# Two trunk layers on eight cores: six pairs of key buffers, a new order at each couple boundary, and a rebuilt norm and state loop in the second layer

### Which function is being tuned?

```python
h = rmsnorm(x, norm_g[0]) * (1 + scale) + shift
u, gb, gc, zc, r, k, v, zw = split(h @ w_in)              # layer 1
o_conv = silu(zc) * gb * short_conv(gc * u)
kk = heads(k * k_k);  kk = kk / max(sqrt(sum(kk * kk)), 1e-12)   # per head of 64
k_mod = k * (1 + (iclr - 1) * k_a)
o = wkv7_scan(r, decay, k_mod, kk, iclr, v, s0)           # both directions, summed
gn = (o - mean(o)) * rsqrt(var(o) + eps) * ln_w + ln_b    # per head
o_wkv = (gn + bonus) * silu(zw)
x = x + gate * (concat(o_conv, o_wkv) @ w_out)

h = rmsnorm(x, norm_g[1]) * (1 + scale) + shift
q, k, v, zg = split(h @ w_in2)                            # layer 2
o = gla_chunk_scan(q, k, v, g, s0)                        # both directions, summed
o = o * rsqrt(mean(o * o) + eps) * g_norm * silu(zg)
x = x + gate * (o @ w_out2)
y = rmsnorm(x, final_g)
```

### What does the change do?

It touches each couple's boundary, stage `w4`, the second layer's norm, and both GLA loops; the front and the 34 recurrence steps keep their instructions and order.

- **Key buffers.** `KTS` becomes six sets of two buffers; the clamp writes over the square. `kt0` waits on `kkf` of six blocks earlier. `GST` has two halves, `BVG` two buffers, `XNB` four.
- **Boundary order.** `KRO` writes out PE's order: keys with the `kk` sums threaded in, then receptances. Values are projected ahead of the gate part. ACT, DVE and POOL get new lists to match; POOL's `pool_gn` is split into `pool_bv` and `pool_gsc`.
- **Second layer's norm.** `NTN` has eight buffers; POOL makes blocks 0, 3, 6, DVE blocks 1, 2, 4, 5, 7.
- **GLA loops.** The scaling of the state moves from ACT (60 copies of 128x256) to POOL (15 of 128x1024). In the lower loop `o` comes ahead of the units, and norm, `yt` and transposes of a chunk are done in its own iteration.

```diff
-    KTS = [[T512[0][:], T512[1][:], T512[2][:]], [E[:, 4096 + 512 * k:4608 + 512 * k] for k in range(3)]]
+    KTS = [(T512[2 * k][:], T512[2 * k + 1][:]) for k in range(2)] + [(ef(a, 512), ef(a + 512, 512)) for a in (2048, 3072, 4096, 5120)]
...
-    BVG = E[:, 7936:8960]
-    XNB = [eb(a, 512).rearrange("p (k a v) -> p k a v", k=8, a=2) for a in (8960, 7168)]
+    BVG = [E[:, 7936:8960], E[:, 10240:11264]]
+    XNB = [eb(a, 512).rearrange("p (k a v) -> p k a v", k=8, a=2) for a in (8960, 7168, 12544, 13056)]
...
-    NTN = [ef(14080, 512), ef(14592, 512)]
+    NTN = [T512[k][:] for k in range(4)] + [ef(8192 + 512 * k, 512) for k in range(4)]
...
+    KRO = [('k', 0, 0), ('k', 0, 1), ('k', 0, 2), ('k', 0, 3), ('kk', 0, 0), ('k', 1, 0), ('kk', 0, 1), ('k', 1, 1), ('kk', 0, 2), ('k', 1, 2),
+           ('kk', 0, 3), ('k', 1, 3), ('kk', 1, 0), ('r', 0, 0), ('kk', 1, 1), ('r', 0, 1), ('kk', 1, 2), ('r', 0, 2), ('kk', 1, 3), ('r', 0, 3)] + [('r', 1, t) for t in range(4)]
+    KBANK = {u: RB[n % 6] for n, u in enumerate(KRO)}
...
+        for kind, p, t4 in KRO:
+            bank = KBANK[kind, p, t4]
+            if kind == 'kk':
                 i = 4 * p + t4
                 pe.wait_ge('act', 'kt1', c, i)
...
+            pe_proj_v(pe, c)
             pe_end(pe, c - 1) if c else None
-            pe_proj_v(pe, c)
...
+            gsq = (lambda t4: act_gn_sq(act, c - 1, t4)) if c else (lambda t4: None)
+            grs = (lambda t4: act_gn_rs(act, c - 1, t4)) if c else (lambda t4: None)
+            gsq(0)
             for i in range(8):
                 act_copy_k(act, c, i)
+                act_kt1(act, c, i - 1) if i else None
+                act_norm_kk(act, c, i - 5) if i >= 5 else None
+                grs(0) if i == 1 else gsq(1) if i == 3 else grs(1) if i == 6 else None
+            act_kt1(act, c, 7)
+            act_norm_kk(act, c, 3)
             for i in range(8):
-                act_kt1(act, c, i)
                 act_copy_r(act, c, i)
-                act_norm_kk(act, c, i - 1) if i else None
-                if c:
-                    act_gn_sq(act, c - 1, i // 2) if i % 2 == 0 else act_gn_rs(act, c - 1, i // 2)
-            act_norm_kk(act, c, 7)
+                act_norm_kk(act, c, i + 4) if i < 4 else None
+                if i == 4:
+                    gsq(3)
+                    grs(3)
+                gsq(2) if i == 1 else grs(2) if i == 2 else None
+            act_v(act, c)
             act_end(act, c - 1) if c else None
-            act_v(act, c)
             act_gate(act, c, 0)
...
+            ga = (lambda t4: dve_gn_a(dve, c - 1, t4)) if c else (lambda t4: None)
+            gb_ = (lambda t4: dve_gn_b(dve, c - 1, t4)) if c else (lambda t4: None)
+            ga(0)
+            for i in range(3):
+                dve_kt0(dve, c, i)
+            gb_(0)
+            for i in range(3, 8):
+                dve_kt0(dve, c, i)
+                dve_kt2(dve, c, i - 4) if i >= 4 else None
+                ga(1) if i == 5 else None
+            gb_(1)
+            dve_kt2(dve, c, 4)
+            dve_kt2(dve, c, 5)
+            ga(2)
+            dve_kt2(dve, c, 6)
+            dve_kt2(dve, c, 7)
+            gb_(2)
+            ga(3)
+            gb_(3)
             dve_v(dve, c)
+            for i in range(8) if c else ():
+                dve_wy(dve, c - 1, i)
...
+            bv(0)
+            gsc(0)
+            bv(1)
             for i in range(8):
                 pool_kkf(pool, c, i)
-                if c and i % 2 == 1:
-                    pool_gn(pool, c - 1, i // 2)
+                gsc(1) if i == 2 else None
+                bv(2) if i == 4 else None
+                gsc(2) if i == 5 else None
+            bv(3)
+            gsc(3)
...
+    NDA, NPD = (1, 2, 4, 5, 7), (0, 3, 6)
+
     def dve_norm1(dve, t4):
         dve.wait_ge('act', 'rstd1', t4)
-        for c in range(8):
-            if c % 2:
-                if t4 or c > 1:
-                    dve.wait_ge('act', 'nh1', t4 if c > 1 else t4 - 1, c - 2 if c > 1 else 7)
-                tt(dve, NTN[1], X[:, c, tsl[t4]], RSTD[t4 % 2], ALU.mult).then_inc(*dve.tick('nt1', t4, c))
-            else:
-                dve.wait_ge('pool', 'nt1', t4, c)
-                ts2(dve, HT[:, c, tsl[t4]], NTN[0], G1[:, 1, c:c + 1], MOD[:, 1, c:c + 1], ALU.mult, ALU.add).then_inc(*dve.tick('nh1', t4, c))
+        for n, c in enumerate(NDA):
+            if t4:
+                dve.wait_ge('act', 'nh1', t4 - 1, c)
+            tt(dve, NTN[c], X[:, c, tsl[t4]], RSTD[t4 % 2], ALU.mult).then_inc(*dve.tick('nt1', t4, c))
+            if n in (1, 3, 4):
+                e = NPD[{1: 0, 3: 1, 4: 2}[n]]
+                dve.wait_ge('pool', 'nt1', t4, e)
+                ts2(dve, HT[:, e, tsl[t4]], NTN[e], G1[:, 1, e:e + 1], MOD[:, 1, e:e + 1], ALU.mult, ALU.add).then_inc(*dve.tick('nh1', t4, e))
...
+    def pool_sb(pool, z, c):
 
         m = c if z == 0 else 15 - c
         if z == 0 and c == 0:
-            act.wait_ge('dma', 'sg', 0)
-            act.wait_ge('pool', 'ft1')
+            pool.wait_ge('dma', 'sg', 0)
+            pool.wait_ge('pool', 'ft1')
         else:
-            act.wait_ge('pool', 'gff', LASTP(z, (c - 1 + z) // 4))
+            pool.wait_ge('dve', 'gd', z, c + (1 if z else -1), 3)
+            pool.wait_ge('pool', 'gff', LASTP(z, (c - 1 + z) // 4))
         if m >= 2:
-            act.wait_ge('pe', 'go', *((0, m - 2) if m < 10 else (1, 17 - m)))
+            pool.wait_ge('pe', 'go', *((0, m - 2) if m < 10 else (1, 17 - m)))
         else:
-            wait_x_read(act)
-        for h in range(4):
-            if z or c:
-                act.wait_ge('dve', 'gd', z, c + (1 if z else -1), h)
-            acopy(act, SBG[m % 2][:, hv(h)], DG[z][:, hv(h)], fidx(z, c, h)).then_inc(*act.tick('gsb', z, c, h))
+            wait_x_read(pool)
+        h4 = lambda ap: ap.rearrange("p (h v) -> p h v", h=4)
+        tt(pool, h4(SBG[m % 2]), h4(DG[z]), bass.AP(FT, 36 + 4 * c if z else 4 * c, [[132, 128], [1, 4], [0, 256]]), ALU.mult).then_inc(*pool.tick('gsb', z, c))
...
+            pe_o(pe, 1, c)
             for u in UB[i][0:2]:
                 pe_unit(pe, u)
-            pe_o(pe, 1, c)
-            pe_gtr(pe, c + 1, 0) if i else None
+            pe_ta(pe, 20 + i) if i < 4 else None
             for u in UB[i][2:4]:
                 pe_unit(pe, u)
-            pe_gtr(pe, c + 1, 1) if i else None
-            pe_ta(pe, 20 + i) if i < 4 else None
+            pe_gtr(pe, c, 0)
+            pe_gtr(pe, c, 1)
...
+            act_gsq(act, c)
+            act_grs(act, c)
             for u in UB[i][0:2]:
                 ev_unit(act, u)
-            act_gsq(act, c)
-            act_yev(act, c + 1, 0) if i else None
+            act_kt(act, 20 + i) if i < 4 else None
             for u in UB[i][2:4]:
                 ev_unit(act, u)
-            act_yev(act, c + 1, 1) if i else None
-            act_grs(act, c)
-            act_kt(act, 20 + i) if i < 4 else None
+            act_yev(act, c, 0)
+            act_yev(act, c, 1)
...
-            dve_yt(dve, c + 1) if i else None
             dve_cs(dve, 20 + i) if i < 4 else None
             dve_os(dve, c)
             dve_grd(dve, c)
             dve_k(dve, 20 + i) if i < 4 else None
+            ou = [u for u in UB[i] if u[0] == 'o']
+            for u in ou[:1]:
+                dve_x3(dve, u)
+            dve_yt(dve, c)
             dve_att(dve, 20 + i) if i < 4 else None
-            for u in UB[i]:
-                dve_x3(dve, u) if u[0] == 'o' else None
-        dve_yt(dve, 0)
+            for u in ou[1:]:
...
+        pool_sb(pool, 0, 0)
         for i in range(8):
             n = 8 + 2 * i if i < 4 else 12 + i
             if i == 0:
                 pool.wait_ge('pe', 'u', ('q', 1, 3))
                 pool.h.dma_start(out=eb(6144, 2048), in_=d_ovz[2]).then_inc(*pool.landing('wz0', 'z', 0))
+            pool_sb(pool, 0, i + 1) if i < 7 else None
+            pool_gout(pool, i) if i % 2 else None
             pool_prep(pool, n)
-            pool_gout(pool, i) if i % 2 else None
             pool_prep(pool, n + 1) if i < 4 else None
         pool.wait_ge('pe', 'u', ('v', 8, 1))
         pool.h.dma_start(out=ow(0, 4096), in_=d_owout).then_inc(*pool.landing('wout', 'owo'))
-        for i in range(4):
-            pool_prep(pool, 20 + i)
+        pool_sb(pool, 1, 7)
+        for i in range(7):
+            pool_prep(pool, 20 + i) if i < 4 else None
+            pool_sb(pool, 1, 6 - i)```

Three places of the order, written as kernel line, operation, output and inputs, repetitions.

The first is PE at the second couple's boundary, before: `T_1,CF` and `E,CF` are the `kk` sums, the others r projections.

```order
991 L273 MATMUL ps<-HT,G 128x512 x72
992 L273 MATMUL ps<-T_1,CF 128x512
993 L273 MATMUL ps<-HT,G 128x512 x8
994 L273 MATMUL ps<-E,CF 128x512
995 L273 MATMUL ps<-HT,G 128x512 x8
996 L273 MATMUL ps<-T_1,CF 128x512
997 L273 MATMUL ps<-HT,G 128x512 x8
```

(22 more changed lines are left out.)

178 lines of the change are left out of this document (66 added, 112 removed).

### Where does the old version spend its time?

The page is one execution under the profiler, slowest core; times in us unless marked ns, Lnnn a source line. Parts: engine busy times, 40 slices in busy tenths (PEclk is TensorE's granted clock), DMA queues, the critical chain, the costliest instruction groups (busy, mean ns, idle before and its releaser), DMA issues.

```text
span 2508.1 us, 88103 instructions; the slowest of 8 cores (2493.9 to 2508.1 us)
## 1 busy us (share of the span) xinstructions
PE 1784.1 (71%) x35222; PEld 1187.3 (47%) x35304; DVE 1464.6 (58%) x3023; ACT 1238.1 (49%) x2554; POOL 988.2 (39%) x1383
## 2 busy tenths in 40 slices
PE   1599998577777557677665677756777768598656
PEld 0244443366664246566344566624666643244322
DVE  1576542377773557776346677544677765447445
ACT  2422212467664346665335676433666633457653
POOL 0433321466551346554226665223555531313200
PEclk9899999778787867877786787777678779799877
DMA  9265442010000002000000100000000035301402
GB/s 263 84 151 134 73 119 78 2 30 9 8 8 8 4 7 37 6 8 13 3 5 13 31 8 8 12 0 5 6 15 8 8 70 191 67 23 29 126 18 76
DMA packets 40834, 110.61 MB, mean 44 GB/s; under 512 B 4304, under 2 KB 10960, under 8 KB 37232
## 3 DMA queue, kind: packets, MB, share of 16 engines
q1 hardware_dynamic: 28288, 73.90, 9.0%
q0 software_dynamic: 12144, 31.07, 7.5%
HBM read 110.85 MB, written 25.17 MB: 54 GB/s over the span
## 4 chain that ended last, share of the span: by engine, by line
PE 49%; issue 13%; ACT 12%; DVE 12%; POOL 10%; DMA 2%; DVEq 0%; ACTq 0%; SPq 0%; POOLq 0%
PE ps L273 49%; POOL E L287 6%; ACT E L277 5%; DVE E L287 3%; DVE E L290 2%; DMA E<-ada 2%; POOL G L287 2%; DVE G L287 1%; DVE T L1577 1%; ACT E L919 1%; POOL T L287 1%; ACT E L920 1%; POOL FT L287 1%; DVE HT L281 1%; DVE T L284 0%
## 5 line engine op out<-in xcount | busy, mean ns | idle before, releaser
L273 PE MATMUL ps<-E 64*64 64x64 bf16 (+1 forms) x22592 | 754.1, 219 | 282.0 <-ACT E L277 110.3
L273 PEld LDWEIGHTS ps<-E 64*64 64x64 bf16 x22592 | 661.0, 129 | 372.0 <-issue 363.8
L277 ACT ACTIVATE E<-ps 128x512 bf16<-128x512 f32 (+2 forms) x1088 | 534.8, 520 | 470.2 <-PE ps L273 457.1
L287 POOL TENSOR_TENSOR E<-G,E 128x256 f32<-128x256 bf16 (+2 forms) x288 | 257.5, 894 | 461.6 <-ACT E L908 306.0
L287 DVE TENSOR_TENSOR E<-ps,E 128x256 bf16<-128x256 f32 (+1 forms) x704 | 302.9, 443 | 138.3 <-PE ps L273 125.6
L287 DVE TENSOR_TENSOR E<-ps,CB 128x512 bf16<-128x512 f32 (+1 forms) x400 | 229.3, 600 | 175.5 <-PE ps L273 174.6
L273 PE MATMUL ps<-G,E 64*64 64x64 bf16 (+1 forms) x3544 | 293.9, 229 | 35.9 <-DVE BON L1112 13.5
L273 PE MATMUL ps<-HT,E 128*128 128x512 bf16 x1189 | 270.1, 385 | 34.8 <-ACT E L277 12.2
L273 PEld LDWEIGHTS ps<-G,E 64*64 64x64 bf16 (+1 forms) x3544 | 203.6, 126 | 65.6 <-issue 53.5
L273 PE MATMUL ps<-HT,G 128*128 128x512 bf16 x803 | 212.7, 416 | 20.6 <-ACT E L880 17.6
L273 PEld LDWEIGHTS ps<-HT,E 128*128 128x128 bf16 x1216 | 119.4, 99 | 180.4 <-issue 45.4
(11 more groups left out here) (172 smaller groups left out, 2642.3 us busy)
## 6 DMA issues: line engine op xcount, KB each, us to landing
...
G<-x SPq DMA_DIRECT2D x8, 1024.0 KB, 10.7
E<-ewout POOLq DMA_DIRECT2D x2, 2048.0 KB, 17.3
...
```

The costliest lines, as they stand in the source:

```text
L273: return pe.h.matmul(out, lhsT, rhs, start=start, stop=stop)
L277: return act.h.activation(out=out, in_=in_, func=ACT.Copy)
L287: return e.h.tensor_tensor(out=out, in0=a, in1=b, op=op)
```

### How fast was the old version?

| what | before |
| --- | --- |
| median of 3 runs | 2520.31 us (2519.47 to 2559.83) |
| the profiled execution, its own time | 2509.64 us |
| its span, slowest core (core 2) | 2508.1 us |
| spans of the 8 cores | 2493.9 to 2508.1 us |
| TensorE busy | 1784.1 us, 71% of the span |
| VectorE, ScalarE, GpSimd busy | 58%, 49%, 39% |

### What was predicted before the run?

With no engine full at the later boundaries, the order of the lists was taken to set their time; terms -10 - 88 - 3 - 8 + 12 - 22 = -119 us took the median from 2520.31 to 2401, range 2350 to 2465.

### What happened to the run time?

Change in run time: -4.0%.

The change takes the kernel from 2520.16 to **2417.48 us** (medians of four runs each; 2415.81 to 2420.9 after); the ratio is 0.9595, 95% interval 0.9576 to 0.9614. Forecast were 2401, 2350 to 2465. The profiled execution of the changed kernel took 2417.9 us, with spans of 2404.3 to 2416.4 by core.

What follows compares the result with a forecast made beforehand.

Steps and rivals of the forecast that it cites:

- recurrence: Four recurrence stretches of 308 us: left alone by the change; forecast wrong if they change by over 5 us each.
- lower loop: Second layer's lower GLA loop: waits for ScalarE's transpose evacuations go, SiLU's 17.3 us stay; -22 us, bounds 0 and -45.
- boundaries: Three later couple boundaries with group norm: 80 us each against 109.9, 108.7 and 109.4; -88 us, bounds -118 and -43.
- w4: Stage up to the output projection: last xn some 7 us earlier, wy and SiLU after the last block; -3 us.
- first boundary: First couple boundary, no group norm: six sets remove TensorE's waits; -10 us, bounds 0 and -12.
- norm: Second layer's norm: eight buffers break the engines' turn-taking, 13 us stop down to about 11; -8 us, bounds 0 and -16.
- upper loop: Upper GLA loop: gcx waits for GpSimd's scaling and state output in the last four iterations; +12 us, bounds 0 and +20.
- a ring: Boundaries: two key buffer sets make block i wait for block i-2's GpSimd multiplication, with group-norm turns between.
- The bounding list: Later boundaries: VectorE's list up to the last variance, 31.5 us of own work, 50 us with waits and meetings.
- Meetings with GpSimd: Later boundaries: VectorE and GpSimd operations exclude each other over SBUF; six meetings of 1.0 to 1.9 us, 7 us a boundary.
- The sign that I gave: Lower loop: waits for ScalarE's transposes gone, total near 105 us.
- Rival 2: Group-norm list becomes the bound: boundaries 95 us (+45), half the lower loop's gain (+11); 2457 us, chance 0.15.

Runs made afterwards that it cites:

- e3: Kernel before with six key buffer sets and the two sets' waits taken out, lists as before; ratio 0.9893 to the kernel before.
- b1: Changed kernel with ScalarE's square and root of group norm block 3 behind all receptance copies; boundaries 78.7, 78.3, 78.2 us, ratio 0.9532.
- m1: Changed kernel with GpSimd's bonus product of block 1 right behind that of block 0; boundaries 81.4, 81.7, 80.4 us, ratio 0.9546.
- u1: Changed kernel with the upper loop's state scaling back on ScalarE; upper loop 121.7 us, ratio 0.9546.
- u2: Changed kernel with GpSimd's first preparation ahead of the scaling and state output in each upper-loop iteration; upper loop 125.6 us.
- s1: Kernel before with the change's second layer alone (norm, scaling on GpSimd, lower loop); ratio 0.9976, recurrence stretches 1243.9 us in sum.

### Why was the prediction right, and where not?

The median came within 17 us of the forecast, and part of that is luck: execution for execution the kernel gained 92 us where 119 were forecast, and the before execution profiled lay 11 us under its median, that of after at its own. The sum was 28 us too deep for the profiled execution. The terms that missed make it up: recurrence 12, lower loop 13, boundaries 4, w4 4, less 6 for first boundary, norm and upper loop, which came out 1.5 to 2.4 us better than forecast each.

- **First boundary, right** (-11.5 for -10). The `kk` sums stand in steps of 2.59 us without a stop. e3 shows that the sets alone give 10.1.
- **Later boundaries, right in size and list, the ring less so** (82 us for 80). I called the two buffer sets a ring with the lists' turns in it; e3 shows that six sets with the old lists give 5 of the 28 us, and the rest came only with the new lists; the new lists with two sets were not run. The bounding list was the one named: the last variance came 52.5 us after the boundary's start (770.03) where 50 were forecast, and the fourth value group waited behind the root of block 3; b1 removed that. From there on 28.3 us, for 26.6 and some half clock (granted clock 0.53 in the 3.54 us after the stop, 0.99 in the 7.1 us behind them). The first stop of 3.54 us, at a clamp behind `gn_b(1)`, I had not listed.
- **Meetings with GpSimd, right in number and size; their price open.** I counted six and 7 us. On core 1 the second boundary has seven lengthened operations up to the last variance, 7.3 us together (two of them the 1.3 and 1.7 us extra shown above), beside some 14 us of waits, and m1 shows the cause. The Trainium skill, page "SBUF — State Buffer", section "Who interferes with whom", has the rule for the two-input multiplication; this case's trace agrees, 2.92 us beside GpSimd and 1.21 without. I charged them all to the path. m1 does not test that, since it moved a meeting and left 7.0 us of them; how much of the 7 us the waits would have swallowed stays open.
- **w4, wrong** (+1.3 for -3). Over the eight cores the last `xn` came 35.5 us after the stage's start where it was 41.3: 5.8 earlier, for 7 forecast. From there to the output projection it took 11.4 us where it was 4.4: 7 more, for 4 forecast. So the larger part of the miss is the gate behind the last block, where TensorE still stood 2.05 us for VectorE's `wy` before the pairs ran at 2.2. I also gave w4 no meetings. VectorE's list there, from 1960.99 to 1995.88, runs nearly without a gap, with four operations lengthened that were not before, three sums of 2.73 us where 1.23 is the length alone and a scaling of 1.75 where 0.17 is, 6.1 us together; no run takes these away, so what they cost the stage is not shown:

```profile
1973.34 1.22 DVE L287 TENSOR_TENSOR G<-G,LNS 128x1024 f32<-128x1024 f32 x1
1974.66 2.73 DVE L287 TENSOR_TENSOR E<-G,E 128x1024 bf16<-128x1024 f32 x1
...
1973.63 2.69 POOL L287 TENSOR_TENSOR G<-G,GST 128x1024 f32<-128x1024 f32 x1 [1.93 <-DVE G L287]
```

- **Norm, right** (-8.5 for -8; the rest of the -10.4 is 1.9 us in the head, which I had not listed). From `Exp` to the end of ScalarE's block pass 8.7 us (2068.46 to 2077.19) where it was 11.5; the stop fell from 13.08 to 10.33, forecast 11.
- **Upper loop, right in size and cause, only partly in place** (+10.0 for +12). On core 1, stops of 3.83 and 1.94 at `ta` came in two of the last four iterations, the odd ones; I had listed all four. Two more of 2.30 came in the first four iterations, where TensorE waits for GpSimd's scaled queries (`gq`), which stand behind the same two operations; I had not listed them. In u1 none of these stops is left, in u2 none is over 1.5 us.
- **Lower loop, wrong** (-8.6 for -22). The failed step is "both halves stand at the iteration's end ... and `o` runs ahead": I took a wait off TensorE without asking what chain stood behind it. The transposes' waits did go, but with `gtr(c)` in its own iteration the gate chain and the output chain are in series on ScalarE's list, 14 us in an odd iteration, and the lists gained 0.7 at most. What was gained is the scaling's departure from ScalarE, which I had priced at nothing for this loop. The waits for SiLU, which I said would stay at 17.3, fell to 9.8 on core 1. The sign that I gave, a total near 105 us, did not follow from my own -22 either, which makes 115 to 117.
- **Recurrence, 0, right** as far as the change goes, though this pair of executions differs by 11.9; s1, b1 and m1 agree within 0.4.

Rival 2 (group norm the bound at 95 us, half of the lower loop) had one piece right: its 11 us of lost lower loop came, by another cause than the late root that it named; its boundary did not.
